# A ring of rounded weights three deep instead of four from the first cross-attention's output projection on, and two transposes placed inside products

### Which function is being tuned?

```python
for l in range(2):
    h = rmsnorm(x, norm_mix[l])
    x = x + (recurrence_and_convolution(h) if l == 0 else window_attention(h))
    q = rmsnorm(x, norm_xattn[l]) @ xattn_w_q[l]                 # XQ0.. / XQ1..
    k, v = split(rmsnorm(mem) @ xattn_w_kv[l])                   # K0.., V0.. / K1.., V1..
    x = x + (softmax(q @ k.T / 16) @ v) @ xattn_w_o[l]           # XO0.. / XO1..
    gate, up = split(rmsnorm(x, norm_ffn[l]) @ ffn_w_in[l])      # FI0_n / FI1_n
    x = x + (silu(gate) * up) @ ffn_w_out[l]                     # FO0.. / FO1..
return rmsnorm(x, norm_final)
```

### What does the change do?

The ring still has four buffers for the first 19 split units. From number 19 (XO00 unit 0) on, `ring_place` goes round three of them, and ScalarE waits for the third unit before instead of the fourth. The fourth buffer becomes a slot of the stream as soon as unit number 15 (XQ00 unit 1) has been used; a unit that lands there keeps its remainder there too. In layer 1, `carried_turn(3)` goes from behind `memory_scores(0)` to its middle, and `fold_turn(5, 1)` from behind the products of FI1_0 unit 0 to their middle.

```diff
 RING = 4
+NARROW = 19
+def ring_place(n):
+    return n % RING if n < NARROW else (n - NARROW) % (RING - 1)
 def plan_slots():
-    free += [(u, RAW + SPLIT_NUMBER[u] % RING, ("used", u), len(UNITS)) for u in SPLIT_UNITS[-RING:]]
+    free += [(u, RAW + ring_place(SPLIT_NUMBER[u]), ("used", u), len(UNITS)) for u in SPLIT_UNITS[1 - RING:]]
+    spare = SPLIT_UNITS[NARROW - RING]
+    free += [(spare + 0.5, RAW + RING - 1, ("used", spare), len(UNITS))]
 def low(u):
+            if slot == RAW + RING - 1:
+                return w_hi[:, RING - 1]
 def split_hi(act, units):
-                kt, pair = UNITS[u][0], n % RING
+                kt, pair = UNITS[u][0], ring_place(n)
                 wait_landed(act, u)
                 if n >= RING:
-                    used_free(act, SPLIT_UNITS[n - RING])
+                    used_free(act, SPLIT_UNITS[n - RING if n < NARROW else n - RING + 1])
 def split_lo(dve, units):
-                kt, pair = UNITS[u][0], n % RING
+                kt, pair = UNITS[u][0], ring_place(n)
 def gemm(...):
-                    slot = SPLIT_NUMBER[u] % RING
+                    slot = ring_place(SPLIT_NUMBER[u])
 def memory_scores(half):
-                        if half and k == KT // 2:
-                            prob_turn(0)
+                        if k == KT // 2:
+                            if half:
+                                prob_turn(0)
+                            else:
+                                carried_turn(3)
 ...
                 memory_scores(0)
-                carried_turn(3)
                 memory_scores(1)
 ...
-                direct("FI1_0", 0, own_rows, halves("a_ready", 8), units=(0,))
-                fold_turn(5, 1)
+                direct("FI1_0", 0, own_rows, halves("a_ready", 8), units=(0,), inside=lambda: fold_turn(5, 1), before=2)
```

More of the change, by code:

```diff
@@ L259, in plan_slots @@
         _, slot, event, until = free.pop(at)
-        assert u >= FIRST_DIRECT or slot not in HIGH_SLOTS
+        assert u >= FIRST_DIRECT or slot not in HIGH_SLOTS[:-1]
         homes.append((slot, event))
```

### What does the profiler show before the change?

The page is one execution under the profiler, slowest core; times in us unless marked ns, Lnnn a source line. Parts: engine busy times, 40 slices in busy tenths (PEclk is TensorE's granted clock), DMA queues, the critical chain, the costliest instruction groups (busy, mean ns, idle before and its releaser), DMA issues.

```text
span 456.5 us, 7850 instructions; the slowest of 8 cores (454.0 to 456.5 us)
## 1 busy us (share of the span) xinstructions
PE 440.3 (96%) x2727; PEld 332.1 (73%) x2727; DVE 256.4 (56%) x389; ACT 217.5 (48%) x320; POOL 27.7 (6%) x29
## 2 busy tenths in 40 slices
PE   8899999999999999999999999999999999999983
PEld 8679987779996588887888888746554775666652
DVE  1971999999986466688999979413220101100001
ACT  3846777642427366669877768125413311211100
POOL 0040004201200000000000000020100000000000
PEclk9999999999999999999999999999999999999998
DMA  7999997499669998899999999999999999999981
GB/s 149 274 333 332 321 341 277 128 340 331 195 212 311 331 332 282 265 299 334 340 322 302 321 340 327 335 330 340 328 340 332 315 339 331 330 347 340 335 271 33
DMA packets 21366, 136.75 MB, mean 300 GB/s; under 512 B 2376, under 2 KB 3144, under 8 KB 5840
## 3 DMA queue, kind: packets, MB, share of 16 engines
q1 hardware_dynamic: 21184, 136.12, 91.2%
q10 hardware_dynamic: 144, 0.13, 0.1%
HBM read 135.97 MB, written 0.26 MB: 298 GB/s over the span
## 4 chain that ended last, share of the span: by engine, by line
PE 77%; DMA 12%; DVE 3%; ACT 3%; SPq 2%; issue 1%; POOLq 0%; DVEq 0%; ACTq 0%
PE gemm_ps L649 13%; PE gemm_ps L628 10%; PE gemm_ps L630 10%; PE gemm_ps L629 10%; DMA w_extra<-in_stream 9%; PE gemm_ps L653 6%; PE gemm_ps L665 5%; PE aux_ps L581 4%; DMA xt_raw<-in_x_feat 3%; PE gemm_ps L624 2%; PE gemm_ps L623 2%; PE gemm_ps L625 2%; PE gemm_ps L680 2%; PE aux_ps L1009 2%; PE aux_ps L1029 2%; SPq L537 2%
## 5 line engine op out<-in xcount | busy, mean ns | idle before, releaser
L464 DVE TENSOR_TENSOR w_low<-w_raw,w_hi 128x2048 fp32r<-128x2048 f32 (+2 forms) x39 | 82.5, 2123 | 12.3 <-ACT w_hi L455 12.2
L455 ACT ACTIVATE w_hi<-w_raw 128x2048 fp32r<-128x2048 f32 (+2 forms) x39 | 69.1, 1782 | 13.5 <-DMA w_raw<-in_stream 9.0
L628 PE MATMUL gemm_ps<-w_hi,a_hi 128*128 128x512 f32 x120 | 48.8, 407 | 0.9 <-DVE w_extra_low L464 0.7
L630 PE MATMUL gemm_ps<-w_hi,a_lo 128*128 128x512 f32 x120 | 47.0, 392 | 0.0
L649 PE MATMUL gemm_ps<-w_raw,a_full 128*64 128x256 f32 x368 | 43.8, 383 | 0.0
L464 DVE TENSOR_TENSOR w_extra_low<-w_extra,w_hi 128x2048 fp32r<-128x2048 f32 (+1 forms) x18 | 39.0, 2169 | 4.6 <-ACT w_hi L455 4.6
L649 PEld LDWEIGHTS gemm_ps<-w_raw,a_full 128*64 128x64 f32 x368 | 25.0, 137 | 14.1 <-issue 2.5
L455 ACT ACTIVATE w_hi<-w_extra 128x2048 fp32r<-128x2048 f32 (+1 forms) x18 | 32.7, 1820 | 3.3 <-PE gemm_ps L630 3.3
L1745 DVE SCALAR_TENSOR_TENSOR conv_y<-arena,vec,conv_y 128x128 f32<-128x128 f32 x120 | 34.2, 357 | 0.1
L2104 POOL TENSOR_TENSOR stat<-stat,minus_half 128x1 f32<-128x1 f32 (+2 forms) x11 | 11.2, 1016 | 356.2 <-DVE stat L1886 161.2
L628 PEld LDWEIGHTS gemm_ps<-w_hi,a_hi 128*128 128x128 f32 x120 | 22.5, 188 | 6.8 <-issue 2.5
(11 more groups left out here) (258 smaller groups left out, 822.4 us busy)
## 6 DMA issues: line engine op xcount, KB each, us to landing
w_raw<-in_stream SPq DMA_DIRECT2D x73, 1024.0 KB, 16.0
w_extra<-in_stream SPq DMA_DIRECT2D x35, 1024.0 KB, 12.3
w_late<-in_stream SPq DMA_DIRECT2D x12, 1024.0 KB, 24.5
w_raw<-in_stream SPq DMA_DIRECT2D x4, 512.0 KB, 11.7
xt_raw<-in_x_feat SPq DMA_DIRECT2D x3, 512.0 KB, 10.9
w_extra<-in_stream SPq DMA_DIRECT2D x3, 512.0 KB, 7.9
mem_tok<-in_mem SPq DMA_DIRECT2D x1, 1024.0 KB, 28.4
xt_raw<-in_x_feat SPq DMA_DIRECT2D x2, 256.0 KB, 5.4
```

What stands on the lines that cost most here:

```text
L455: nc.scalar.activation(w_hi[:, pair, 0:kt], home(u)[:, 0:kt], ACT.Copy).then_inc(w_hi_ready, 1)
L464: nc.vector.tensor_tensor(low(u)[:, 0:kt], home(u)[:, 0:kt], w_hi[:, pair, 0:kt].bitcast(F32), ALU.subtract).then_inc(w_lo_ready, 1)
L628: nc.tensor.matmul(o, hi(k), w_hi[:, slot, n], start=first, stop=False)
L630: mm = nc.tensor.matmul(o, lo(k), w_hi[:, slot, n], start=False, stop=last)
```

### How fast was the old version?

| what | before |
|---|---|
| time, median of 3 runs | 456.04 us (456.03 to 458.1) |
| profiled execution | 458.06 us, span 456.5 us on the slowest core |
| spans of the 8 cores | 454.0 to 456.5 us |
| granted TensorE clock, mean | 0.995 to 0.998 |
| TensorE busy (PE) | 440.3 us, 96% |
| VectorE busy (DVE) | 256.4 us, 56% |
| ScalarE busy (ACT) | 217.5 us, 48% |
| moved by DMA | 136.75 MB, mean 300 GB/s |
| share of the 16 DMA engines in 180 to 190 us | 0.73 |
| the same in 200 to 440 us | 0.99 to 1.01 |

### What happened to the run time?

Slower: a run takes 2.9% more time than it did.

| what | before | after |
|---|---|---|
| time, median | 456.49 us (4 runs, 456.03 to 458.1) | 469.48 us (4 runs, 469.19 to 469.96) |
| ratio | | 1.0287, 95% interval 1.0267 to 1.0306 |
| profiled execution | 458.06 us, span 456.5 | 469.29 us, span 467.7 |
| spans of the 8 cores | 454.0 to 456.5 us | 466.2 to 467.7 us |
| granted TensorE clock, mean | 0.995 to 0.998 | 0.985 to 0.989 |

The change makes the kernel 13.0 us slower.

A forecast was written before the change was run, and what follows sets the result against it. TensorE and, from about 195 us, the DMA engines were both taken to set the end. TensorE's 9.5 us of stalls less 3.4 gained gave 6.1, the stream some 6.4; 456.0 + 6.3 = 462.3 us, range 458.5 to 465.5.

The forecast's parts named there:

- The three stalls: TensorE waits behind ScalarE's copies of XO00 unit 1, XO01 unit 0 and XO01 unit 1: 4.9, about 1.3, about 3.3 us.
- In all 9.5 us of TensorE: Sum of the cross-attention waits behind ScalarE's copies, taken as TensorE's whole delay from the narrower ring.
- Gains of 3.4 us: At most 1.9 us of waiting for the stream's last two units, plus 0.8 and 0.7 us where two transposes fill waits.
- The stream ends 6.4 us later: End of the weight stream: slots freed 9.5 us later, the extra slot giving 3.1 back, so some 6.4 us later.
- the two ends: End of the kernel: TensorE ends 6.1 us later, the stream some 6.4 us later; 6.3 us was added.
- A ring of three fits the feed-forward: Feed-forward: copy, remainder and product take 7 us, within three units of 2.8 us, so the round of three still fits.

The follow-up runs named there:

- the repaired order: Changed kernel with ScalarE and VectorE work that TensorE needs first put ahead of waiting copies: 490.73, 489.81, 478.55 us beside 492.27, 489.5, 479.25 for the kernel before.
- the chip of the 478.55 us: Third chip, where the changed kernel with ScalarE's and VectorE's order altered took 478.55 us beside 479.25 for the kernel before.

### Why was the prediction wrong?

The forecast was 462.3 us, slower by 6; measured were 469.48, slower by 13.0. The direction and the mechanism of the stalls were right. The delay of TensorE was put at 9.5 us and was 14.7, because what a stall does to the work behind it was left out; and the gains taken back, 3.4 us, were about twice what the time shows.

**The main cause.** With a ring of three, ScalarE's copies of XO00 unit 1 and of both XO01 units must wait until TensorE has used V01 unit 0, V01 unit 1 and XO00 unit 0, and ScalarE works in its program order, so the exponentials of the softmax, the eviction of V01 and the second half of the attended rows, which TensorE needs next, stood behind copies that it needed only later. The exponentials moved from 177.38 to 183.56 us, right behind a copy that had waited 7.9 us, although the maxima they need were ready by 178.1. The Trainium skill, page "PSUM — Partial Sum Buffer", section "Engine vs sequencer instructions", states that ScalarE's queue is strictly first in, first out. The trace agrees with that rule: the first exponential started at 183.56 us, as the copy that had waited (1.91 us long, from 181.75) came to its end. The stretch of TensorE's work around it grew from 15.5 to 30.2 us. With the same change and another order on ScalarE and VectorE all three stalls were gone, and the kernel took 489.8 us where the changed one took 502.3 and the one before 489.5.

**The three stalls: right.** The prediction gave 4.9, 1.3 and 3.3 us, in all 9.5. TensorE's waits measured 3.97 + 0.38, 0.85 + 0.49 and 3.43 us, in all 9.1; the first was 0.5 us shorter than forecast.

**"In all 9.5 us of TensorE": the step that failed.** It took the work around the stalls at its earlier length. But after the stall of 4 us TensorE, busy again, was granted a clock of 0.50 from 186 to 192 us (it had fallen just before work began again, at about 185.4), and again from about 206 to 209 us after that of 3.4 us; one matmul of 512 columns started 0.43 us behind the last instead of 0.23. The delay came to 14.7 us and not 9.5. With needless matmuls in the stalls and every real wait kept, the granted clock stayed up, the stretch took 26.4 instead of 30.2 us, and the spans of cores whose granted clock was full otherwise fell from 466.8 to 463.0 us. (The 463.0 and the 466.8 were not measured side by side; where both kernels ran on one chip, the stretch took 26.7 and 30.2 us, and the whole kernel 499.06 and 502.3.) So the 14.7 us are 9.1 of waits, 3.8 that the clock is shown to cost, and 1.8 that are left. These 1.8 lie at the same three places, since with the stalls filled the stretch was still 5.4, 1.7 and 3.6 us longer there than before the change, against waits of 4.35, 1.34 and 3.43. More than half of them, 1.1 us, are at the first place, where the eight transposes had to be done in two parts; why stopping and restarting costs this much was not tried by itself. The Trainium skill, page "TensorE: Matmul & The Clock Gate", section "What's actually happening", states that idleness of TensorE brings its clock from 2.4 down to 1.2 GHz and sustained work releases it; the trace agrees with both levels.

**Gains of 3.4 us: right for one core, too large for the time.** The prediction took back 1.9 us of waiting for the last units and 1.5 us at the two transposes. On the slowest core of each profiled execution it came out so: TensorE was 14.6 us late at the second product of the feed-forward (213.27 before, 227.84 after) and 11.2 us late at the end (last residual at 449.56 before, 460.79 after), so 3.4 us were won in between, and no wait for a transfer was left. With the two transposes moved alone, their waits were gone too. But the 1.9 us come from the slowest core of an execution of 458.06 us, and they were taken off a median of 456.0. The other seven cores of that execution waited 0 to 0.9 us for the last units, and between the same two places they took 1.0 to 2.4 us longer than the changed kernel's median core, not 3.3. By the median times the kernel lost 13.0 us with 14.7 us of delay in the stretch, so about 1.7 us were won. With the repaired order, which keeps the gains and has no stall, cores at the full clock were 0.9 us faster than with the kernel before on the same chip: 1.5 us at the transposes less the 0.4 us below are 1.1.

**The stream ends 6.4 us later: too little, and without effect.** It was worked out from slots freed 9.5 us late; with them freed 14.7 us late, its transfers ran to about 455 us instead of about 446. TensorE, which used the last unit at 459.64, did not wait for it. The prediction had the two ends within 0.3 us of each other and took 6.3 us, between its 6.1 and 6.4, for the sum without saying why; after the change TensorE alone sets the end.

**A ring of three fits the feed-forward: right.** With the narrowing moved four units on, to the first unit of the feed-forward, the kernel took 490.98 us beside 492.27 before on the same chip, with no such stall. In the changed kernel one wait of 0.4 us at 295 us is all that TensorE waits for the ring there that it did not wait for before.

### What carries over to other kernels?

When a ring gets shallower, list for each fill the use that it now waits for, and what stands behind that fill in the same engine's program; the depth may be enough in the steady state and still stall where the engine has other duties between fills. Here the remedy is to put what the consumer needs next ahead of a fill that will wait. And price a new stall of TensorE above its own length: look in the trace for what the granted clock does to the products behind a stall of similar length, and add it. And before a wait is taken off a median time, look whether the other cores have it: one that only the slowest core of one execution shows is not won in the others.

### What did the runs show of the hardware?

TensorE's 3.97 us without a matmul ended at 185.6 us; the granted clock was 0.50 from about 185.4 us and stayed there until about 192 us. In the second case a stall of 3.43 us was followed by 1.3 us of products at the full clock before the clock fell (0.39 us a matmul at 205.5, 0.63 at 206.0), with shorter stops of 0.85 and 0.49 us some time ahead of it. So the fall can come after work has begun again, and the stall's own stretch may still show 1.00 (202 to 204 us). The short stops alone did not lower it: with the long stalls filled, the stops of 0.53, 0.85 and 0.49 us were left, and the granted clock was 1.00 throughout from 180 to 212 us on a core whose clock was full otherwise.

On two of the chips of the experiments the cores were granted 0.81 in many stretches with TensorE busy throughout, in the kernel with the repaired order for example (core 1 of the run that took 489.81 us):

```profile
210.00:215.00 5.00, 5.00 (x22) 4.18 (x22) 5.00 (x5) 3.85 (x8) 0.00 (x0) 0.81 1.00 339
```

The Trainium skill, page "TensorE: Matmul & The Clock Gate", section "Seeing it yourself", names a peak-current limit that takes a die to 13/16 of the clock once three of its cores run dense matmuls. The trace agrees in the figure, 0.81. It does not agree in when: where the kernel before took 456.49 us, all eight cores ran its matmuls at a mean of 0.995 to 0.998 with TensorE 96% busy, and on the chip of the 478.55 us two cores of a die had a mean of 0.933 beside two of the same die at 0.995, so here the measurements decide. What set the limit off on some chips and cores and not on others, no run here shows.
